# The final norm of an encoder block: the first half of the tokens beside the last down products

**Profile.** The page is one execution under the profiler, slowest core; times in us unless marked ns, Lnnn a source line. Parts: engine busy times, 40 slices in busy tenths (PEclk is TensorE's granted clock), DMA queues, the critical chain, the costliest instruction groups (busy, mean ns, idle before and its releaser), DMA issues.

```text
span 3622.9 us, 45078 instructions; the slowest of 8 cores (3617.0 to 3622.9 us)
## 1 busy us (share of the span) xinstructions
PE 3510.4 (97%) x17256; PEld 1662.1 (46%) x17256; DVE 1467.9 (41%) x2261; ACT 593.6 (16%) x1039; POOL 339.1 (9%) x643
## 2 busy tenths in 40 slices
PE   7999999999989999999999999997999999999996
PEld 3444444444444445445445445553444444444442
DVE  5534322324663222222222466657562323232236
ACT  3000000001242101101101233333540000000011
POOL 0101000000110101111011000000010000000001
PEclk9999999999999999999999999998999999999998
DMA  7544355444995847657657554333045443554447
GB/s 161 90 76 82 61 83 90 73 73 88 189 160 99 134 77 123 116 87 124 110 92 135 95 87 73 68 65 88 24 87 89 74 75 62 85 90 70 74 77 174
DMA packets 140065, 342.14 MB, mean 94 GB/s; under 512 B 32464, under 2 KB 44880, under 8 KB 139600
## 3 DMA queue, kind: packets, MB, share of 16 engines
q0 software_dynamic: 91376, 291.41, 49.5%
q1 hardware_dynamic: 48480, 47.84, 4.5%
HBM read 606.19 MB, written 20.19 MB: 173 GB/s over the span
## 4 chain that ended last, share of the span: by engine, by line
PE 93%; DVE 3%; DMA 2%; issue 1%; ACT 1%; SPq 0%; DVEq 0%; ACTq 0%; POOLq 0%
PE ps L570 58%; PE ps L610 25%; PE ps L514 3%; PE ps L737 2%; PE ps L752 2%; DMA wfm<-w1gu 1%; PE ps L547 1%; PE ps L556 1%; PE ps L713 1%; PE ps L699 1%; DMA HB<-xT_oth 1%; DVE HB L1439 1%; PE ps L621 1%; DVE RS L1028 0%; SPq L1538 0%
## 5 line engine op out<-in xcount | busy, mean ns | idle before, releaser
L570 PE MATMUL ps<-XN,wfm 128*128 128x512 bf16 x10224 | 2234.9, 379 | 26.5 <-DVE XN L1034 16.5
L570 PEld LDWEIGHTS ps<-XN,wfm 128*128 128x128 bf16 x10224 | 998.0, 98 | 1211.4 <-issue 62.3
L610 PE MATMUL ps<-actb,wd 128*128 128x512 bf16 x4224 | 913.6, 379 | 0.0
L610 PEld LDWEIGHTS ps<-actb,wd 128*128 128x128 bf16 x4224 | 413.3, 98 | 498.3
L848 ACT ACTIVATE sg<-sg 128x512 f32<-128x512 f32 x264 | 166.3, 630 | 2222.6 <-DVE sg L1077 2222.6
L1105 DVE SCALAR_TENSOR_TENSOR HB<-ps,HB 128x512 f32<-128x512 f32 x384 | 265.3, 691 | 537.6 <-PE ps L610 537.6
L1085 DVE TENSOR_TENSOR sg<-sg,ps 128x512 f32<-128x512 f32 x264 | 181.3, 687 | 611.2 <-PE ps L570 595.6
L1077 DVE TENSOR_TENSOR sg<-ps,RS 128x512 f32<-128x512 f32 x264 | 182.2, 691 | 601.2 <-PE ps L570 600.3
L1089 DVE TENSOR_TENSOR actb<-sg,RS 128x512 bf16<-128x512 f32 x264 | 182.6, 692 | 29.3 <-DVE sg L1085 2.3
L1458 POOL DMA_DIRECT2D wfm<-w1gu x176 | 93.5, 534 | 1003.2 <-PE ps L570 932.5
L795 ACT ACTIVATE sqg<-HB 128x512 f32<-128x512 f32 x210 | 131.5, 629 | 206.3 <-DVE HB L1105 157.0
(11 more groups left out here) (155 smaller groups left out, 1339.8 us busy)
## 6 DMA issues: line engine op xcount, KB each, us to landing
wfm<-w1gu POOLq DMA_DIRECT2D x176, 512.0 KB, 6.8
wd<-w1d POOLq DMA_DIRECT2D x128, 352.0 KB, 5.0
wfm<-w2gu POOLq DMA_DIRECT2D x88, 512.0 KB, 5.2
wfm<-win POOLq DMA_DIRECT2D x68, 512.0 KB, 5.9
wd<-w2d POOLq DMA_DIRECT2D x80, 352.0 KB, 6.0
HB<-xT_oth SPq DMA_DIRECT2D x16, 512.0 KB, 16.0
HB<-xT_own SPq DMA_DIRECT2D x32, 256.0 KB, 6.5
wfm<-wck POOLq DMA_DIRECT2D x16, 512.0 KB, 9.4
```

Of the source, the lines that this page charges most:

```text
L570: ins = nc.tensor.matmul(ps[:, 0:w], wt[:, k, :], XN[:, k, hf * 512:hf * 512 + w], start=k == 0, stop=k == KC - 1)
L610: ins = nc.tensor.matmul(ps[:], wd[:, j, :], ACTB[j][:, hs(hf)], start=j == 0, stop=j == G - 1)
```

**Old kernel.**

| what | value |
|---|---|
| time, median of 3 runs | 3627.91 us (3624.69 to 4116.28) |
| the profiled execution: its own time | 3623.92 us |
| the profiled execution: span of the slowest core | 3622.9 us |
| spans of the 8 cores | 3617.0 to 3622.9 us |
| TensorE busy, share of the span | 3510.4 us, 97% |
| VectorE busy | 1467.9 us, 41% |
| ScalarE busy | 593.6 us, 16% |
| chain that ended last: TensorE, VectorE | 93%, 3% |

**Task.**

```python
h = h + 0.5 * swiglu(rmsnorm(h, ffn2_norm), ffn2_w_gate, ffn2_w_up, ffn2_w_down)
return rmsnorm(h, final_norm)

def rmsnorm(x, g):
    y = x * rsqrt(mean(x * x, axis=-1) + 1e-6)
    return y * g

def swiglu(x, w_gate, w_up, w_down):
    return (silu(x @ w_gate) * (x @ w_up)) @ w_down
```

**Change tried.** The sum over the first half (`stat('fin', 0)`) moves into the order of the down products, behind the third tile of the second half. ScalarE takes its root behind the square of the fourth tile, VectorE its reciprocal behind the fifth; behind each of the eight tiles after that VectorE makes two of the first half's sixteen products. The second half's steps stay at the end. The output goes out in 16 stores of 2 chunks (512 KB) in place of 8 stores of 4 chunks (1 MB).

```diff
 # tensor_program, ffn: behind the matmuls of a down tile
                     ins.then_inc(pe_done.h, pe_done.up(('down', p, gi, oc, hf)))
                     pe_done.also(('wd', m))
+                    if p == 2 and gi == NG - 1 and (oc, hf) == (2, 1):
+                        stat('fin', 0, 'F')
...
         ffn(2, 'f2')
-        for hf in range(2):
-            stat('fin', hf, 'F')
+        stat('fin', 1, 'F')
 # scalar_program, ffn
                 sq(after, n, oc, hf)
+                if p == 2 and (oc, hf) == (3, 1):
+                    root('fin', 0)
...
         ffn(2, 'f2', 'fin')
-        for hf in range(2):
-            root('fin', hf)
+        root('fin', 1)
 # vector_program, ffn
                     if last and n >= 2:
                         add_square(after, n - 2, *order[n - 2])
+                    if last and after == 'fin' and n == KC + 4:
+                        inverse('fin', (0,))
+                        own()
+                    if last and after == 'fin' and n > KC + 4 and n <= KC + 12:
+                        for c in range(2 * (n - KC - 5), 2 * (n - KC - 5) + 2):
+                            finish(c, 0)
...
+        def finish(c, hf):
+
+            V.scalar_tensor_tensor(out=HB[:, c, hs(hf)], in0=HB[:, c, hs(hf)], scalar=GN[:, 5 * KC + c:5 * KC + c + 1],
+                                   in1=RS['fin'][:, hs(hf)], op0=ALU.mult, op1=ALU.mult).then_inc(
+                dve_done.h, dve_done.up(('xn', 'fin', hf, c)))
...
         ffn(2, 'f2', 'fin')
-        for hf in range(2):
-            dve.wait_ge(act_done, act_done.at(('root', 'fin', hf)))
-            V.reciprocal(out=RS['fin'][:, hs(hf)], in_=RS['fin'][:, hs(hf)]).then_inc(
-                dve_done.h, dve_done.up(('rs', 'fin', hf)))
-            own()
-            for c in range(KC):
-                V.scalar_tensor_tensor(out=HB[:, c, hs(hf)], in0=HB[:, c, hs(hf)],
-                                       scalar=GN[:, 5 * KC + c:5 * KC + c + 1], in1=RS['fin'][:, hs(hf)],
-                                       op0=ALU.mult, op1=ALU.mult).then_inc(
-                    dve_done.h, dve_done.up(('xn', 'fin', hf, c)))
+        inverse('fin', (1,))
+        own()
+        for c in range(KC):
+            finish(c, 1)
 # moves_program
         for hf in range(2):
-            for c in range(0, KC, 4):
-                sp.wait_ge(dve_done, dve_done.at(('xn', 'fin', hf, c + 3)))
-                nc.sync.dma_start(out=ov[:, c:c + 4, hs(hf)], in_=HB[:, c:c + 4, hs(hf)]).then_inc(
+            for c in range(0, KC, 2):
+                sp.wait_ge(dve_done, dve_done.at(('xn', 'fin', hf, c + 1)))
+                nc.sync.dma_start(out=ov[:, c:c + 2, hs(hf)], in_=HB[:, c:c + 2, hs(hf)]).then_inc(
                     out_out.h, out_out.up((hf, c), 16))
-        sp.wait_ge(out_out, 128)
+        sp.wait_ge(out_out, 256)
```

**Estimate beforehand.** TensorE was taken to set the pace until its last down product, then a serial VectorE chain and the last store; -14.0 + 4 + 1.0 - 1.3 and about 1 more gave -9 us: likeliest 3619 us, range 3611 to 3628.

**After the run.** About level: a run takes 0.28% less time than it did.

| what | before | after |
|---|---|---|
| time, median of the undisturbed runs | 3627.4 us (8 runs) | 3616.5 us (5 runs) |
| ratio of after to before, 95% interval | | 0.9972 [0.9960, 0.9985] |
| the profiled execution: its own time | 3623.92 us | 3617.03 us |
| the profiled execution: span of the slowest core | 3622.9 us (core 7) | 3616.0 us (core 0) |
| spans of the 8 cores | 3617.0 to 3622.9 us | 3607.0 to 3616.0 us |

The ratio is worth 10.2 us of 3627.4, with an interval from 5.4 to 14.5 us. The median of all ten runs after the change, 3706.88 us, holds five in which the cores of one die ran at a lower clock than those of the other, and such runs of either kernel are left out.

What follows compares the result with a forecast made beforehand.

Steps and rivals of the forecast that it cites:

- reciprocal and products of the first half: VectorE's serial end: a 3.35 us reciprocal and 10.69 us of products move under the second half's tiles, -14.0 us.
- VectorE's debt at the last tile: Second half's down tiles: two products per tile overfill VectorE, which enters the end some 4 us later than before.
- first sum in TensorE's stream, and stalls: Second half's down products: the first half's sum now stands in TensorE's stream and adds about 1.0 us.
- second sum on a TensorE that waited: Behind the last tile: a sum that finds TensorE waiting takes about 1 us more.
- last store half as large: Very end: the last store, 4.9 us for 1 MB, is halved and takes 1.3 us less.
- second half's reciprocal and products: Behind the last tile: this VectorE work stays at the end, forecast change 0.
- A few us of stall would hide under VectorE's debt: Last tiles: stores meet weight loads, and a few us of TensorE stall would not show behind late VectorE.
- The strongest way to be slower: Last tiles: 4 MB of stores hold loads back some 11 us and stalling TensorE loses its clock: about 3634 us.
- The eight banks cover the debt: Second half's tiles: eight banks cover VectorE's lateness, forecast to grow from about 2.5 us to 6.3.

**Why the prediction was right.**

The forecast of about 9 us less, to 3619 us, was right in direction and close in size: the kernel took 3616.5 us, 10.2 us less by the ratio, and its tail (on one core, from the opening square of the second half's sum to the last instruction) fell by 10.4 us in the mean of the cores, alike on all eight. The main cause is that one reciprocal and sixteen products of VectorE, 14.07 us in a row in the kernel before, left the serial end and ran beside the second half's tiles; with this overlap alone and the old stores of 1 MB the end was 8.47 us shorter (73.50 to 65.03 us). The smaller stores gave the rest: alone, in the kernel before, they made the end 1.74 us shorter.

Term by term, from core 7 before and core 0 after (the tail fell from 73.37 to 63.05, by 10.32 us). "Debt" is how late VectorE takes a tile that TensorE has finished.

| term | forecast, us | measured, us | how it is read |
|---|---|---|---|
| reciprocal and products of the first half | -14.0 | -14.07 | 3589.66 to 3603.73 before, gone from the end |
| VectorE's debt at the last tile | +4 | +3.30 | 0.11 behind TensorE before, 3.41 after |
| first sum in TensorE's stream, and stalls | +1.0 | +1.30 | TensorE ends 34.72 us into the tail before, 36.02 after |
| second sum on a TensorE that waited | +1 | +0.85 | last update to reciprocal, 5.30 us before, 6.15 after |
| last store half as large | -1.3 | -1.72 | last product to the end, 5.03 us before, 3.31 after |
| second half's reciprocal and products | 0 | +0.02 | 14.14 us before, 14.16 after |

- The debt and the first sum are to be read together: where TensorE ends later, VectorE is less late. On core 1, where TensorE never waited for weights, the debt at the last tile grew by 3.74 us and the first sum cost 0.86; on core 0 they are 3.30 and 1.30. On all eight cores VectorE's last update comes 39.41 to 39.43 us into the tail, 4.60 us later than on core 7 before, where the forecast had 5.0.
- The debt was forecast at 2.5 us behind the reciprocal, 6.3 at its peak and some 4 at the end; on core 1 it was 2.7, 5.8 and 3.85. The peak was too high because the forecast took 2.85 us for a tile with two products. Its own durations, two of 0.69 and two of 0.67, add up to 2.72, which is what such a round took; for the 0.13 us more it gives no reason. In the rows of such a round an operation behind a wait for the one ahead starts 0.10 us after its end, others start 0.08 us before it, and the gaps and overlaps all but cancel.
- That the debt is paid at the end, and not hidden, was argued from the rows and then shown: with one product behind each of eleven tiles, in place of two behind each of eight, VectorE was 0.1 us behind at the last tile and the end was another 2.52 us shorter.
- The 1 us for the second sum was met by luck. The forecast had a sum that takes 1 us longer when it finds TensorE waiting, and the sum did take 2.04 us. But in the kernel before this sum was not on the chain that ended last: it ran beside a load of ScalarE's table for the root, 1.28 us, and the first root waited for that load, although its own sum was ready at 3585.11. After the change the load lies under the tiles, and the second sum stands on the chain in its place: 2.04 us came, 1.28 went. The forecast put the load at nothing. The rows of the kernel before are under this list.
- The last store gave 0.4 us more than the 1.3 forecast: 1.72 us here and 1.74 in the mean of the cores with the small stores alone.
- "A few us of stall would hide under VectorE's debt" held. TensorE waited up to 1.55 us for weights on one core in the second half, and the last product came no later there. With the stores held until the last tile no core stalled, which shows that the stores delayed the loads.
- The strongest way to be slower, stores that hold the loads back by 11 us and a TensorE that loses its clock, did not come. The slowest load took 10.4 us against 7.5 at most in the same stretch of the kernel before on that core, so the stores cost a load up to about 3 us, and the granted clock stayed at 1.00 up to the last down product on that core and on core 0. The Trainium skill, "DMA: Bandwidth & Descriptors", section "Queues, rings and completion order", states that each engine serves the queues in turn, packet by packet; the landing times bear out that loads go on beside the stores, and the trace shows no packet's order.
- "The eight banks cover the debt" held, though one row seems to say otherwise: a wait of TensorE of 0.28 us, up to 3581.69, put down to a product of VectorE. With the stores held VectorE was just as far behind (3.8 us), and no core waited. The weight load for that tile, issued at 3572.45 us, took 9.0 us to land, to about 3581.45: the row is a late load, with the name of what VectorE finished at that moment.

```profile
3587.57 1.28 ACT L806 ACT_TABLE_LOAD   x1 [1.80 <-DVE ACC L1041]
3587.58 1.70 PE L521 MATMUL ps<-ACC,ONF 128*128 128x512 f32 x2 [2.48 <-DVE ACC L1041]
3588.87 1.27 ACT L806 ACTIVATE RS<-ps,EPSB 128x512 f32<-128x512 f32 x2
```

**What to carry to other kernels.**

Where a norm or another pass over a whole tensor ends a kernel, order the last matmuls so that half of the rows are done early, and run that half's pass in the idle time of the engine beside the other half; the gain is that engine's serial time less what it falls behind. Then follow the chain that is left from its start: other steps come onto it and go off it with the move, here a sum of 2.04 us and a table load of 1.28. Fill each gap with no more than it holds: two products per tile overfilled a tile of 2.38 us by 0.34 and cost 2.5 us at the end against one per tile with the rest in the next wait. Start the stores with the first finished piece, and make the last one small; stores that were saved up for a quieter stretch cost 2.6 us, since they ran into the final ones.

**What the runs showed of the hardware.**

- Halving the stores cost no bandwidth. With the small stores alone in the kernel before, the slices of the DMA view inside both trains show 362 to 394 GB/s, and in the kernel before with 1 MB 354 to 410 GB/s. What shrank is the time from the last product to the end, 1.7 us.
- One sum (two matmul instructions of 128 x 512 in f32) took 1.02 us in TensorE's stream and 2.04 us after TensorE had waited 6.63 us. This window, from just behind the last tile, shows a granted clock of 0.62 in the mean; behind it the clock is 0.50, its lower level of 1.2 GHz:

```profile
3589.00:3599.00 10.00, 2.04 (x2) 0.50 (x2) 6.40 (x11) 2.58 (x4) 0.00 (x0) 0.62 0.29 108
3599.00:3616.00 17.00, 0.00 (x0) 0.00 (x0) 13.57 (x17) 0.00 (x0) 0.00 (x0) 0.50 0.66 247
```

The wait alone does not decide it. In the kernel with one product per tile TensorE waited 3.99 us ahead of this sum on core 0 and on core 2. On core 0 the granted clock between 3589 and 3590 us was 0.50 and the sum took 2.05 us; on core 2 it was 1.00 there, and the sum took 1.10 us:

```profile
3589.65 1.10 PE L521 MATMUL ps<-ACC,ONF 128*128 128x512 f32 x2 [3.99 <-DVE ACC L1043]
```

- ScalarE loaded one table for the first root (1.28 us at 3561.58), and then went from squares to the second root at 3597.74 with no further load. In the kernel before the load (1.28 us at 3587.57) was part of the end, and now it is off it. The Trainium skill, "ScalarE: Activation LUTs", section "What ACT_TABLE_LOAD costs", gives about 1283 ns for the load, and the trace agrees; it adds a drain of about 1380 ns, and here the root began 1.30 us after the load's start, with no such time between.
